# Down product of a mixture of experts: plain fp32, or three fp32r products of high and low parts

## The chip, the core and the metric

The kernel runs on one core of a Trainium2 chip (trn2). The metric is the device time of one launch in microseconds. Before the change it is 1712.46 us, the median of three runs (1706.33 to 1713.07). The profile used here is of one more execution, which took 1714.16 us.

## The reference

The program is one step of a two-layer decoder trunk for 576 token rows (512 of a prompt, 64 of samples) with a width of 1024. Each layer is a token mixer, a layer norm, a mixture of experts, and a layer norm. The change concerns the experts only. There are 16 of them, each with an inner width of 256, and each token takes two:

```python
combine = jnp.sum(jax.nn.one_hot(top_idx, N_EXPERTS, dtype=jnp.float32) * top_w[..., None], axis=-2)
hg = jnp.einsum('ntd,edf->ntef', h, w_gate)
hu = jnp.einsum('ntd,edf->ntef', h, w_up)
act = jax.nn.silu(hg) * hu * combine[..., None].astype(h.dtype)
return jnp.einsum('ntef,efd->ntd', act, w_down)
```

All tensors are float32. For one expert the gate and up products are (rows x 1024) by (1024 x 512), the down product is (rows x 256) by (256 x 1024).

## The kernel before

The stage `experts` (line 1521) sorts the rows by expert into chunks of up to 128 rows; a chunk belongs to one expert. A layer has 14 fixed chunks (`STATIC`, written out one after the other) and then pairs of chunks in a hardware loop (`Fori`), whose number is read from a register. In the profiled execution each layer runs the loop once: 16 chunks a layer, 32 in all.

Every engine has its own instruction list and runs it in order; semaphores tie the lists together. In the text below, chunk n goes through these steps:

- SP loads the expert's gate/up weights (2 MB, `load_gu`) and down weights (1 MB, `load_dw`) into rings of three slots. A slot is loaded again when the product that read it is done.
- POOL gathers the chunk's rows with an indirect DMA, two chunks ahead, and scatters the output rows. Both go through its one queue.
- ACT (`gate_up_high`, L1719) casts the gate/up weights to fp32r, the high part, in four pieces of 128x1024. DVE (`gate_up_low`, L1866) subtracts that from the weights, which leaves the low part, in place. The rows are transposed on PE (L1646), and ACT and DVE split them in the same way (`rows_high` L1724, `rows_low` L1932).
- PE (`gate_up`, L1662 to L1664) forms the product of each of 8 blocks of 128 in three fp32r products: high by high, low by high, high by low. That is 24 matmuls of 512 columns.
- ACT computes a tanh (L1728), DVE two products (`hidden`, L1939 and L1941), which makes silu(gate) times up. PE transposes this hidden tile in two pieces (L1670), ACT copies it to `hidT` (`hidden_copy`, L1732).
- PE forms the down product D(n) (`down`, L1681): four matmuls of 512 columns in plain fp32, from `hidT` and the weights as loaded. ACT copies the two output halves out of PSUM (`output_copy`, L1739 and L1740).

The fixed chunks are software-pipelined. In step n, PE's list has gate_up(n), the hidden transposes of n-1, the row transposes of n+1, and D(n-1). ACT's has gate_up_high(n+1), hidden_copy(n-1), rows_high of n+1, tanh(n), output_copy(n-1). DVE's has gate_up_low(n+1), rows_low of n+1, hidden(n). The looped pair is not pipelined like that: PE's list has gate_up, the next rows' transposes, the hidden transposes and D of the same chunk, and ACT casts both chunks' gate/up weights ahead of the first tanh.

Of the kernel before, what the change touches and what calls it, by code (L numbers as in the profile page):

```python
# [14 lines left out]
F32 = mybir.dt.float32  # L15
# [1505 lines left out]
def experts(k):  # L1521
# [7 lines left out]
    dw_in = [sem(f"down_in{n}") for n in range(RING_E)]  # L1529
    idx_ready, x_in = sem("idx_ready"), [sem("rows_in_a"), sem("rows_in_b")]  # L1530
    w_hi, w_lo = sem("gate_up_high"), sem("gate_up_low")
    xt_done, xt_hi, xt_lo = sem("rowsT_done"), sem("rowsT_high"), sem("rowsT_low")
    gu_done, tanh_ready, silu_ready, h_ready = sem("gate_up_done"), sem("gate_tanh_ready"), sem("silu_ready"), sem("hidden_ready")
    ht_done, ht_out, dn_done, y_out = sem("hiddenT_done"), sem("hiddenT_out"), sem("down_done"), sem("y_out")
# [5 lines left out]
    with ExitStack() as outer:  # L1540
# [5 lines left out]
        with ExitStack() as ctx:  # L1546
# [2 lines left out]
            S3 = [128, NTT, E]  # L1549
            gu, guL = two_types(nc, ctx, "gate_up", [128, RING_E, 4096])  # L1550
            guH = [t[:, :, :].rearrange("p a t -> p (a t)")[:, 0:4096] for t in (k.oT_low, k.xT_low)]
            dw = sb("down", [128, RING_E, 2048])
            NTAB = MAXCH + 2
            table = sb("slot_table", [128, 2, NTAB], I32)
            idx = [sb("row_idx_a", [128, 1], I32), sb("row_idx_b", [128, 1], I32)]
# [2 lines left out]
            xTH, xTL = sb("rowsT_high", [128, KT_D, 128], F32R), sb("rowsT_low", [128, KT_D, 128], F32R)  # L1558
            tgt = [sb("gtanh_a", [128, FE]), sb("gtanh_b", [128, FE])]
            h1 = [sb("hid_a", [128, FE]), sb("hid_b", [128, FE])]  # L1560
            hT = sb("hidT", [128, 2, 128])
            with ExitStack() as routing:
                def sr(name, shape, dt=F32):
                    return routing.enter_context(nc.sbuf_tensor(name, shape, dt))
# [13 lines left out]
                lane = sr("lane", [128, 2, NTT])  # L1578
                unused = sr("slot_unused", [128, 2, NTAB])
            y = [sb("y_a", [128, D]), sb("y_b", [128, D])]  # L1580
            block = ctx.enter_context(nc.Block())

            XB, GB, HB, YB = 0, 2, 4, 5
# [38 lines left out]
            def _(pe):  # L1622
# [50 lines left out]
                def down(ch, first=False):  # L1673
                    if not first:

                        pe.wait_ge(y_out, ch.n)
                    pe.wait_ge(ht_out, ch.n + 1)
                    pe.wait_ge(dw_in[ch.slot], ch.nth * 16)
                    for n in range(2):
                        for f in range(2):  # L1680
                            last = pe.matmul(ps[:, YB + n, :], hT[:, f, :],  # L1681
                                             dw[:, ch.slot, f * D + n * 512:f * D + (n + 1) * 512],
                                             start=(f == 0), stop=(f == 1))
                    last.then_inc(dn_done, 1)

                pe.wait_ge(x_in[0], 16)
# [18 lines left out]
            @block.scalar  # L1705
            def _(act):
                act.wait_ge(k.lg_done, NTT)
                act.wait_ge(ex_clear, 1)
                act.activation(ex[:, 0:NT, :], ps[:, LOGITS, 0:NT * E].rearrange("p (i e) -> p i e", i=NT), ACT.Exp, scale=-1.0)
                act.activation(ex[0:NS, NT, :], ps[0:NS, LOGITS, NT * E:NTT * E], ACT.Exp, scale=-1.0).then_inc(ex_ready, 1)  # L1710

                def gate_up_high(ch, early=False):
                    act.wait_ge(gu_in[ch.slot], ch.nth * 16)
                    if not early:

                        act.wait_ge(gu_done, ch.n - 1)
                    for q in range(PIECES):
                        cols = slice(q * PW, (q + 1) * PW)
                        act.copy(guH[ch.side][:, cols], gu[:, ch.slot, cols]).then_inc(w_hi, 1)  # L1719

                def rows_high(count):
                    act.wait_ge(xt_done, count)
                    for h in range(2):
                        act.copy(xTH[:, 4 * h:4 * h + 4, :], ps[:, XB + h, :].rearrange("p (a t) -> p a t", a=4)).then_inc(xt_hi, 1)  # L1724

                def gate_tanh(ch):
                    act.wait_ge(gu_done, ch.n + 1)
                    act.activation(tgt[ch.side][:, :], ps[:, GB + ch.side, 0:FE], ACT.Tanh, scale=0.5).then_inc(tanh_ready, 1)  # L1728

                def hidden_copy(ch):  # L1730
                    act.wait_ge(ht_done, ch.n + 1)
                    act.copy(hT[:, :, :], ps[:, HB, 0:256].rearrange("p (a t) -> p a t", a=2)).then_inc(ht_out, 1)  # L1732

                def output_copy(ch, early=False):
                    act.wait_ge(dn_done, ch.n + 1)
                    if not early:

                        act.wait_ge(y_stored[ch.side], ch.half * 16)
                    act.copy(y[ch.side][:, 0:512], ps[:, YB, :])  # L1739
                    act.copy(y[ch.side][:, 512:1024], ps[:, YB + 1, :]).then_inc(y_out, 1)  # L1740

                gate_up_high(fixed_chunk(0), True)
                rows_high(1)
                for n in range(STATIC):
                    if n + 1 < STATIC:
                        gate_up_high(fixed_chunk(n + 1), n + 1 < 2)
                    if n:
                        hidden_copy(fixed_chunk(n - 1))
                    rows_high(n + 2)
                    gate_tanh(fixed_chunk(n))  # L1750
                    if n:
                        output_copy(fixed_chunk(n - 1), n - 1 < 2)
                hidden_copy(fixed_chunk(STATIC - 1))
                output_copy(fixed_chunk(STATIC - 1))
                with act.Fori(0, pairs(act)) as p:
                    two = [looped_chunk(p, a) for a in range(2)]
                    gate_up_high(two[0])
                    for a in range(2):
                        if a == 0:
                            gate_up_high(two[1])  # L1760
                        gate_tanh(two[a])
                        rows_high(two[a].n + 2)
                        hidden_copy(two[a])
                        output_copy(two[a])
# [46 lines left out]
            def _(dve):  # L1811
# [117 lines left out]
                def rows_low(count):  # L1929
                    for h in range(2):  # L1930
                        dve.wait_ge(xt_hi, count * 2 - 1 + h)
                        dve.tensor_tensor(xTL[:, 4 * h:4 * h + 4, :], ps[:, XB + h, :].rearrange("p (a t) -> p a t", a=4),  # L1932
                                          xTH[:, 4 * h:4 * h + 4, :].bitcast(F32), ALU.subtract).then_inc(xt_lo, 1)

                def hidden(ch):
                    tg = tgt[ch.side][:, :]
                    dve.wait_ge(tanh_ready, ch.n + 1)

                    dve.scalar_tensor_tensor(tg, tg, 1.0, ps[:, GB + ch.side, 0:FE], ALU.add, ALU.mult).then_inc(silu_ready, 1)  # L1939
                    dve.wait_ge(silu_ready, ch.n + 1)  # L1940
                    dve.tensor_tensor(h1[ch.side][:, :], tg, ps[:, GB + ch.side, FE:2 * FE], ALU.mult).then_inc(h_ready, 1)  # L1941

                rows_low(1)
                for n in range(STATIC):
                    if n + 1 < STATIC:
                        gate_up_low(fixed_chunk(n + 1))
                    rows_low(n + 2)
                    hidden(fixed_chunk(n))
                with dve.Fori(0, pairs(dve)) as p:
                    two = [looped_chunk(p, a) for a in range(2)]  # L1950
                    gate_up_low(two[0])
                    for a in range(2):
                        if a == 0:
                            gate_up_low(two[1])
                        hidden(two[a])
                        rows_low(two[a].n + 2)

        with ExitStack() as ctx:  # L1958
            yg = ctx.enter_context(nc.sbuf_tensor("y_rows", [128, NTT, 2, D], F32))
# [159 lines left out]
```

## Time and profile before

| | |
|---|---|
| time of the profiled execution | 1714.16 us |
| its span in the trace | 1712.1 us |
| PE busy (matmuls) | 1448.5 us (85%) |
| DVE busy | 808.1 us (47%) |
| ACT busy | 636.2 us (37%) |
| L1681 PE, down products, 256 rows | 115.7 us, 594 ns each |
| L1719 ACT casts and L1866 DVE subtractions | 128 each; DVE 74.6 and 74.5 us |
| granted PE clock, mean | 0.908 of full |

Engines are PE (matrix), DVE (vector), ACT (scalar), POOL and SP. The busy times are sums over the whole span and hide the stages. The experts' stage runs from about 585 to 810 us in the first layer and from about 1439 to 1660 us in the second. In a timeline row, "x4" merges four instructions in a row, the second number is the time from the first one's start to the last one's end, and what stands in brackets is the idle time ahead and what ended it. Matmul rows overlap: each lasts longer than the distance to the next start.

### The profile page before, as it was taken

The page shows a single profiled execution, that of the slowest core. Times are in us where ns is not written, and L with a number is a line of the kernel's source. Part 1 is how long each engine was busy: PE and PEld are TensorE (multiplying, and loading weights), DVE is VectorE, ACT ScalarE, POOL GpSimd, SP SyncE. Part 2 cuts the span into 40 slices and gives each one's busy share as a digit, 9 for nine tenths or more (in the row PEclk, how much of TensorE's full clock was granted, in tenths as well). Part 3 has the DMA queues.
Part 4 walks back from the last instruction along what each step waited for, and adds up shares of the span by engine and source line. Part 5 has one row for each costly group of instructions (what it writes and reads, how often), then busy time and mean ns, then how long its engine had stood idle before and what let it go on. Part 6 is the DMA issues. An engine that isn't in the chain of part 4 may idle for free. (4 is left out here: it accounts for less than half of the span.)

```text
span 1712.1 us, 23212 instructions
## 1 busy us (share of the span) xinstructions
PE 1448.5 (85%) x9076; PEld 1191.6 (70%) x9076; DVE 808.1 (47%) x1252; ACT 636.2 (37%) x1172; POOL 210.6 (12%) x200
## 2 busy tenths in 40 slices
PE   5899998999999569996278999979999995699952
PEld 4697665999997556664166976659999875466631
DVE  2133666433334466653722246664333345666537
ACT  2242477322221226653223325772222312266532
POOL 0002000000001411111500110000000024011215
PEclk9999899999999669998588998989999996699985
DMA  7424301222230359982443243012222304599724
GB/s 237 128 69 144 99 2 65 70 83 84 93 125 26 153 207 362 353 292 93 164 145 115 63 144 99 2 65 84 80 84 83 124 25 183 199 363 350 284 94 150
DMA packets 71296, 239.13 MB, mean 140 GB/s; under 512 B 27947, under 2 KB 36025, under 8 KB 61517
## 3 DMA queue, kind: packets, MB, share of 16 engines
q1 hardware_dynamic: 61388, 218.41, 36.5%
q0 software_dynamic: 9792, 19.17, 3.2%
q8 instruction: 74, 1.21, 0.3%
q14 instruction: 42, 0.34, 0.1%
HBM read 224.00 MB, written 34.22 MB: 151 GB/s over the span
## 5 line engine op out<-in xcount | busy, mean ns | idle before, releaser
L1310 PE MATMUL ps<-xT_high,w_high 128*128 128x288 f32 x768 | 229.8, 299 | 17.8 <-DVE w_ring_low L1429 17.8
L1311 PE MATMUL ps<-xT_low,w_high 128*128 128x288 f32 x768 | 228.2, 297 | 0.0
L1312 PE MATMUL ps<-xT_high,w_ring_low 128*128 128x288 f32 x768 | 227.2, 296 | 0.0
L463 PE MATMUL ps<-z_w_high_part,oT_low 128*128 128x454 f32 (+1 forms) x320 | 122.1, 382 | 50.2 <-DVE z_w_ring_low L923 34.5
L1310 PEld LDWEIGHTS ps<-xT_high,w_high 128*128 128x128 f32 x768 | 146.2, 190 | 19.9 <-DVE w_ring_low L1429 19.5
L1312 PEld LDWEIGHTS ps<-xT_high,w_ring_low 128*128 128x128 f32 x768 | 146.7, 191 | 0.0
L1311 PEld LDWEIGHTS ps<-xT_low,w_high 128*128 128x128 f32 x768 | 146.7, 191 | 0.0
L1409 ACT ACTIVATE tanh_gate<-ps 128x576 f32<-128x576 f32 x48 | 31.3, 653 | 304.1 <-PE ps L1312 304.1
L1188 POOL TENSOR_SCALAR ln_rs<-ln_mv 128x1 f32<-128x1 f32 (+1 forms) x20 | 18.2, 912 | 852.3 <-DVE ln_mv L1182 852.0
L923 DVE TENSOR_TENSOR z_w_ring_low<-z_w_ring,z_w_high_part 128x908 fp32r<-128x908 f32 (+1 forms) x40 | 44.1, 1103 | 164.8 <-ACT z_w_high_part L770 164.8
L464 PE MATMUL ps<-z_w_ring_low,oT_low 128*128 128x454 f32 (+1 forms) x320 | 120.8, 377 | 0.0
L465 PE MATMUL ps<-z_w_high_part,xT_low 128*128 128x454 f32 (+1 forms) x320 | 120.6, 377 | 0.0
L1681 PE MATMUL ps<-down,hidT 128*128 128x512 f32 x256 | 115.7, 594 | 5.2 <-ACT hidT L1732 2.7
L1228 PE MATMUL ps<-const,x 128*128 128x128 f32 (+1 forms) x160 | 30.3, 359 | 99.2 <-POOL x L1219 82.7
L1457 DVE SCALAR_TENSOR_TENSOR branch_part<-tanh_gate,ps 128x576 f32<-128x576 f32 x32 | 24.1, 754 | 180.1 <-ACT tanh_gate L1409 180.1
L1664 PE MATMUL ps<-gate_up_low,rowsT_high 128*128 128x512 f32 x256 | 103.7, 405 | 0.0
L463 PEld LDWEIGHTS ps<-z_w_high_part,oT_low 128*128 128x128 f32 (+1 forms) x320 | 58.7, 184 | 60.4 <-DVE z_w_ring_low L923 34.7
L1228 PEld LDWEIGHTS ps<-const,x 128*128 128x128 f32 (+1 forms) x160 | 24.8, 197 | 105.6 <-POOL x L1219 86.7
L1866 DVE TENSOR_TENSOR gate_up_low<-gate_up,oT_low 128x1024 fp32r<-128x1024 f32 x64 | 74.6, 1223 | 44.3 <-ACT oT_low L1719 44.2
L1429 DVE TENSOR_TENSOR w_ring_low<-w_ring,w_high 128x1280 fp32r<-128x1280 f32 (+2 forms) x56 | 85.7, 1530 | 18.6 <-ACT w_high L1391 17.1
L1866 DVE TENSOR_TENSOR gate_up_low<-gate_up,xT_low 128x1024 fp32r<-128x1024 f32 x64 | 74.5, 1224 | 33.9 <-ACT xT_low L1719 33.6
L1199 ACT ACTIVATE x<-x,ln_shift,ln_rs 128x1024 f32<-128x1024 f32 (+1 forms) x20 | 24.8, 1241 | 171.2 <-POOL ln_shift L1192 171.2
(326 smaller groups left out, 3319.5 us busy)
## 6 DMA issues: line engine op xcount, KB each, us to landing
gate_up<-in_we SPq DMA_DIRECT2D x32, 2048.0 KB, 10.3
down<-in_we SPq DMA_DIRECT2D x32, 1024.0 KB, 9.1
w_ring<-in_wm SPq DMA_DIRECT2D x32, 640.0 KB, 4.1
z_w_ring<-in_wtm SPq DMA_DIRECT2D x32, 454.0 KB, 3.7
w_ring<-in_wm SPq DMA_DIRECT2D x16, 768.0 KB, 4.5
y_rows<-expert_rows SPq DMA_DIRECT2D x8, 1024.0 KB, 8.3
w<-in_w SPq DMA_DIRECT2D x2, 2048.0 KB, 8.0
sel_pages<-in_sel_pages SPq DMA_DIRECT2D x32, 128.0 KB, 2.1
```

The source lines that it names most:

```text
L463: pe.matmul(out, w[0], x[0], start=first, stop=False)
L464: pe.matmul(out, w[0], x[1], start=False, stop=False)
L465: return pe.matmul(out, w[1], x[0], start=False, stop=last)
L923: return dve.tensor_tensor(low, src, high.bitcast(F32), ALU.subtract)
L1228: last = pe.transpose(k.ps[:, 6 + kk // 4, kk % 4 * 128:kk % 4 * 128 + rows], k.x[0:rows, i, kk * 128:(kk + 1) * 128], k.ident[0:rows, 0:r ...
L1310: pe.matmul(out, w[0], x[0], start=first, stop=False)
L1311: pe.matmul(out, w[0], x[1], start=False, stop=False)
L1312: return pe.matmul(out, w[1], x[0], start=False, stop=last)
L1429: return dve.tensor_tensor(low, src, high.bitcast(F32), ALU.subtract)
L1664: last = pe.matmul(out, xTH[:, kk, :], guL[:, ch.slot, cols], start=False, stop=(kk == KT_D - 1))
L1681: last = pe.matmul(ps[:, YB + n, :], hT[:, f, :], dw[:, ch.slot, f * D + n * 512:f * D + (n + 1) * 512], start=(f == 0), stop=(f == 1))
L1866: dve.tensor_tensor(guL[:, ch.slot, cols], gu[:, ch.slot, cols], guH[ch.side][:, cols].bitcast(F32), ALU.subtract).then_inc(w_lo, 1)
```

## The change

The down weights are split into high and low parts like the gate/up weights, and so is the transposed hidden tile. D(n) is then twelve fp32r matmuls of 512 columns instead of four fp32 ones. ACT casts the down weights in two pieces of 128x1024 into one of two new buffers (`down_high`), DVE subtracts them in place (`down_low`); the hidden copy becomes a cast, and DVE subtracts that too (`hidden_low`). D(n) waits for the low parts. The new buffers lie over memory that the routing used, so that ACT waits for `plan_ready` ahead of its first cast of chunk 1. Loads, gathers, gate/up products and outputs are as they were.

```diff
             guH = [t[:, :, :].rearrange("p a t -> p (a t)")[:, 0:4096] for t in (k.oT_low, k.xT_low)]
-            dw = sb("down", [128, RING_E, 2048])
+            dw, dwL = two_types(nc, ctx, "down", [128, RING_E, 2048])
             NTAB = MAXCH + 2
...
-            hT = sb("hidT", [128, 2, 128])
+            hTH, hTL = sb("hidT_high", [128, 2, 128], F32R), sb("hidT_low", [128, 2, 128], F32R)
...
+            dwH = [sb("down_high_a", [128, 2048], F32R), sb("down_high_b", [128, 2048], F32R)]
...
                         pe.wait_ge(y_out, ch.n)
-                    pe.wait_ge(ht_out, ch.n + 1)
-                    pe.wait_ge(dw_in[ch.slot], ch.nth * 16)
-                    for n in range(2):
-                        for f in range(2):
-                            last = pe.matmul(ps[:, YB + n, :], hT[:, f, :],
-                                             dw[:, ch.slot, f * D + n * 512:f * D + (n + 1) * 512],
-                                             start=(f == 0), stop=(f == 1))
+                    pe.wait_ge(ht_lo, ch.n + 1)
+                    for f in range(2):
+                        pe.wait_ge(d_lo, ch.n * 2 + (f + 1))
+                        for n in range(2):
+                            cols = slice(f * D + n * 512, f * D + (n + 1) * 512)
+                            pe.matmul(ps[:, YB + n, :], hTH[:, f, :], dwH[ch.side][:, cols], start=(f == 0), stop=False)
+                            pe.matmul(ps[:, YB + n, :], hTL[:, f, :], dwH[ch.side][:, cols], start=False, stop=False)
+                            last = pe.matmul(ps[:, YB + n, :], hTH[:, f, :], dwL[:, ch.slot, cols], start=False, stop=(f == 1))
                     last.then_inc(dn_done, 1)
...
                 def hidden_copy(ch):
                     act.wait_ge(ht_done, ch.n + 1)
-                    act.copy(hT[:, :, :], ps[:, HB, 0:256].rearrange("p (a t) -> p a t", a=2)).then_inc(ht_out, 1)
+                    act.copy(hTH[:, :, :], ps[:, HB, 0:256].rearrange("p (a t) -> p a t", a=2)).then_inc(ht_out, 1)
+
+                def down_high(ch, early=False):
+                    act.wait_ge(dw_in[ch.slot], ch.nth * 16)
+                    if not early:
+
+                        act.wait_ge(dn_done, ch.n - 1)
+                    for f in range(2):
+                        cols = slice(f * D, (f + 1) * D)
+                        act.copy(dwH[ch.side][:, cols], dw[:, ch.slot, cols]).then_inc(d_hi, 1)
...
                 gate_up_high(fixed_chunk(0), True)
                 rows_high(1)
+                act.wait_ge(plan_ready, 1)
                 for n in range(STATIC):
                     if n + 1 < STATIC:
                         gate_up_high(fixed_chunk(n + 1), n + 1 < 2)
+                    down_high(fixed_chunk(n), n < 2)
                     if n:
                         hidden_copy(fixed_chunk(n - 1))
                     rows_high(n + 2)
@@ -1758,6 +1772,7 @@
                     for a in range(2):
                         if a == 0:
                             gate_up_high(two[1])
+                        down_high(two[a])
                         gate_tanh(two[a])
                         rows_high(two[a].n + 2)
                         hidden_copy(two[a])
...
+                def down_low(ch):
+                    for f in range(2):
+                        cols = slice(f * D, (f + 1) * D)
+                        dve.wait_ge(d_hi, ch.n * 2 + (f + 1))
+                        dve.tensor_tensor(dwL[:, ch.slot, cols], dw[:, ch.slot, cols], dwH[ch.side][:, cols].bitcast(F32),
+                                          ALU.subtract).then_inc(d_lo, 1)
+
+                def hidden_low(ch):
+                    dve.wait_ge(ht_out, ch.n + 1)
+                    dve.tensor_tensor(hTL[:, :, :], ps[:, HB, 0:256].rearrange("p (a t) -> p a t", a=2),
+                                      hTH[:, :, :].bitcast(F32), ALU.subtract).then_inc(ht_lo, 1)
...
                 for n in range(STATIC):
                     if n + 1 < STATIC:
                         gate_up_low(fixed_chunk(n + 1))
+                    if n:
+                        hidden_low(fixed_chunk(n - 1))
                     rows_low(n + 2)
                     hidden(fixed_chunk(n))
+                    down_low(fixed_chunk(n))
+                hidden_low(fixed_chunk(STATIC - 1))
                 with dve.Fori(0, pairs(dve)) as p:
                     two = [looped_chunk(p, a) for a in range(2)]
                     gate_up_low(two[0])
                     for a in range(2):
+                        down_low(two[a])
                         if a == 0:
                             gate_up_low(two[1])
                         hidden(two[a])
                         rows_low(two[a].n + 2)
+                        hidden_low(two[a])
```

Two places in the lists move. The first is ACT's list in the fixed chunks, before the change: four gate/up casts (to `oT_low` or `xT_low`, whose memory holds the high parts), then the hidden copy, the rows' casts, tanh, and the output copies (`y_a`, `y_b`).

```order
L1719 CAST xT_low<-gate_up 128x1024 x4
L1732 COPY hidT<-ps 128x256
L1724 CAST rowsT_high<-ps 128x512 x2
L1728 ACTIVATE gtanh_a<-ps 128x256
L1739 COPY y_b<-ps 128x512
L1740 COPY y_b<-ps 128x512
```

And after it:

```order
L1722 CAST xT_low<-gate_up 128x1024 x4
L1744 CAST down_high_a<-down 128x1024 x2
L1735 CAST hidT_high<-ps 128x256
L1727 CAST rowsT_high<-ps 128x512 x2
L1731 ACTIVATE gtanh_a<-ps 128x256
L1751 COPY y_b<-ps 128x512
L1752 COPY y_b<-ps 128x512
```

Between the gate/up casts of the next chunk and the hidden cast stand two casts of the down weights.

The second place is DVE's list in the looped pair, from the end of the first chunk's gate/up low parts on. ISA and REGISTER_ALU rows set addresses. Before:

```order
L1865 ISA
L1866 TENSOR_TENSOR gate_up_low<-gate_up,xT_low 128x1024
L1865 REGISTER_ALU
L1866 TENSOR_TENSOR gate_up_low<-gate_up,xT_low 128x1024
L1865 REGISTER_ALU
L1866 TENSOR_TENSOR gate_up_low<-gate_up,xT_low 128x1024
L1865 REGISTER_ALU
L1866 TENSOR_TENSOR gate_up_low<-gate_up,xT_low 128x1024
L1939 SCALAR_TENSOR_TENSOR gtanh_a<-gtanh_a,ps 128x256
L1941 TENSOR_TENSOR hid_a<-gtanh_a,ps 128x256
```

After:

```order
L1954 TENSOR_TENSOR down_low<-down,down_high_a 128x1024
L1953 REGISTER_ALU
L1954 TENSOR_TENSOR down_low<-down,down_high_a 128x1024
L1880 ISA
L1881 TENSOR_TENSOR gate_up_low<-gate_up,xT_low 128x1024
L1880 REGISTER_ALU
L1881 TENSOR_TENSOR gate_up_low<-gate_up,xT_low 128x1024
L1880 REGISTER_ALU
L1881 TENSOR_TENSOR gate_up_low<-gate_up,xT_low 128x1024
L1880 REGISTER_ALU
L1881 TENSOR_TENSOR gate_up_low<-gate_up,xT_low 128x1024
L1966 SCALAR_TENSOR_TENSOR gtanh_a<-gtanh_a,ps 128x256
```

The second chunk's gate/up low parts, and with them the first chunk's hidden products (`gtanh_a`, `hid_a`), now stand behind the first chunk's down low parts.

## Rows read from the trace of the kernel before

**Rows 1.** Busy time by stretch, D(0) to D(12) of each layer.
```profile
core 0: us, PE busy (x) PEld busy (x) DVE busy (x) ACT busy (x) POOL busy (x), PEclk, DMA share, GB/s
...
641.47:765.38 123.91, 121.08 (x506) 84.82 (x505) 75.77 (x92) 75.41 (x116) 24.35 (x24) 1.00 0.91 336
...
1494.65:1619.95 125.30, 121.71 (x507) 84.79 (x505) 75.74 (x92) 75.40 (x116) 24.35 (x24) 1.00 0.89 333
```

**Rows 2.** Timeline, PE, one chunk of layer one (start, us, engine, line, operation).
```profile
682.83 3.60 PE L1681 MATMUL ps<-down,hidT 128*128 128x512 f32 x8
...
691.32 0.39 PE L1663 MATMUL ps<-oT_low,rowsT_low 128*128 128x512 f32 x1
...
691.55 0.39 PE L1664 MATMUL ps<-gate_up_low,rowsT_high 128*128 128x512 f32 x1
...
692.00 1.03 PE L1646 MATMUL ps<-const,rows_b 128*128 128x128 f32 x8
...
692.87 3.60 PE L1681 MATMUL ps<-down,hidT 128*128 128x512 f32 x8
```

**Rows 3.** Timeline, ACT, the same chunk.
```profile
686.46 0.59 ACT L1739 COPY y_a<-ps 128x512 f32<-128x512 f32 x1 [2.07 <-PE ps L1681]
...
687.42 3.90 ACT L1719 CAST xT_low<-gate_up 128x1024 fp32r<-128x1024 f32 x4
...
692.20 0.37 ACT L1732 COPY hidT<-ps 128x256 f32<-128x256 f32 x1 [0.87 <-PE ps L1670]
...
696.50 0.59 ACT L1739 COPY y_b<-ps 128x512 f32<-128x512 f32 x1 [2.07 <-PE ps L1681]
```

**Rows 4.** Timeline, PE: first down product, a row wait, last two down products.
```profile
641.47 3.60 PE L1681 MATMUL ps<-down,hidT 128*128 128x512 f32 x8
...
681.90 1.09 PE L1646 MATMUL ps<-const,rows_a 128*128 128x128 f32 x8 [1.00 <-DMA rows_a<-x_rows,slot_table]
...
1619.95 3.60 PE L1681 MATMUL ps<-down,hidT 128*128 128x512 f32 x8
...
1625.03 3.67 PE L1681 MATMUL ps<-down,hidT 128*128 128x512 f32 x8 [1.27 <-ACT y_a L1740]
```

**Rows 5.** Timeline, ACT, DVE and PE: looped pair of layer one, then two.
```profile
775.18 3.89 ACT L1719 CAST oT_low<-gate_up 128x1024 fp32r<-128x1024 f32 x4
...
778.97 3.88 ACT L1719 CAST xT_low<-gate_up 128x1024 fp32r<-128x1024 f32 x4
...
786.34 0.42 DVE L1939 SCALAR_TENSOR_TENSOR gtanh_a<-gtanh_a,ps 128x256 f32<-128x256 f32 x1 [0.90 <-ACT gtanh_a L1728]
...
1632.32 0.50 PE L1662 MATMUL ps<-oT_low,rowsT_high 128*128 128x512 f32 x1 [3.61 <-DVE gate_up_low L1866]
...
1633.75 3.89 ACT L1719 CAST xT_low<-gate_up 128x1024 fp32r<-128x1024 f32 x4
...
1635.58 4.63 DVE L1866 TENSOR_TENSOR gate_up_low<-gate_up,xT_low 128x1024 fp32r<-128x1024 f32 x4
...
1640.13 0.42 DVE L1939 SCALAR_TENSOR_TENSOR gtanh_a<-gtanh_a,ps 128x256 f32<-128x256 f32 x1
...
1640.58 0.42 DVE L1941 TENSOR_TENSOR hid_a<-gtanh_a,ps 128x256 f32<-128x256 f32 x1
...
1641.19 1.29 DVE L1932 TENSOR_TENSOR rowsT_low<-ps,rowsT_high 128x512 fp32r<-128x512 f32 x2 [0.20 <-ACT rowsT_high L1724]
...
1642.16 3.69 PE L1681 MATMUL ps<-down,hidT 128*128 128x512 f32 x8 [0.67 <-ACT hidT L1732]
```

**Rows 6.** Timeline, DVE, in the static chunks.
```profile
635.69 0.42 DVE L1941 TENSOR_TENSOR hid_a<-gtanh_a,ps 128x256 f32<-128x256 f32 x1
...
688.51 4.66 DVE L1866 TENSOR_TENSOR gate_up_low<-gate_up,xT_low 128x1024 fp32r<-128x1024 f32 x4 [2.80 <-ACT xT_low L1719]
...
1622.42 0.42 DVE L1941 TENSOR_TENSOR hid_b<-gtanh_b,ps 128x256 f32<-128x256 f32 x1
```

**Rows 7.** Busy time by stretch, two microseconds behind the gap of 3.61.
```profile
1634.00:1636.00 2.00, 2.00 (x6) 1.55 (x5) 2.00 (x3) 2.00 (x3) 0.33 (x1) 0.50 0.41 154
```

**Rows 8.** DMA loads of the down weights, 640 to 770 us.
```profile
DMA to landing us min/median/max: 4.9/9.0/9.7
```


## What the change will do: the prediction

> **What bounds the kernel now.** I read the busy time by stretch first. In the two stretches in which the experts' static chunks run (from the first down product of a layer, D(0), to the thirteenth, D(12)) PE is busy 121.08 of 123.91 us and 121.71 of 125.30, DVE and ACT about 75.8 and 75.4, and DMA engines 0.91 and 0.89 [rows 1]. So PE sets the pace there, and DMA is near its own limit. Then the timeline of one chunk. PE runs 24 gate/up products 0.229 us apart, the two transposes of the hidden rows, eight transposes of the next rows, and D: eight rows in 3.60 us, since each of the four fp32 products shows as two [rows 2]. The period is 10.04 us (682.83 to 692.87). ACT in that period: output copies, four gate/up casts in 3.90, a wait, the hidden copy of 0.37, rows casts and tanh, and a wait for D [rows 3]. ACT is never what PE waits for. The reader is to see the gap between the end of the casts (687.42 + 3.90 = 691.32) and the hidden copy at 692.20: 0.87 us is all the room in front of that copy.
>
> Between D(0) and D(12) lie 12 periods, 120.5 us at 10.04; the trace has 123.91 and 125.30 [rows 1]. The other 3.4 and 4.8 us are waits for gathered rows (one row of these shows 1.00 us), while the DMA engines are nearly full [rows 4].
>
> **What the change removes on PE.** D becomes twelve products at the gate/up pace: 11 x 0.229 + 0.39 = 2.91 us where 3.60 stood, 0.69 saved a chunk [rows 2]. 32 chunks (256 rows of D in the trace, 8 each): 22 us, if PE alone mattered.
>
> **What it adds, static part.** Per chunk ACT gets two casts of 128x1024, and the hidden copy becomes a cast; DVE gets two subtractions of 128x1024 and one of 128x256. None of these has a row, but each has a twin of its shape. Casts start 3.79/4 = 0.947 apart (775.18 to 778.97), low parts 4.55/4 = 1.137 apart (1635.58 to 1640.13) [rows 5]; the small subtraction with a PSUM operand I take as the hidden product, 0.42 [rows 6]. Busy sums per period would be 6.3 + 1.9 = 8.2 on ACT and 6.3 + 2.3 + 0.4 = 9.0 on DVE, both under PE's 10.04 - 0.69 = 9.35. By the sums it fits. By the order it does not: the down casts stand before the hidden cast on ACT, which is in order, and D now also waits for the hidden low part.
>
> The chain from one D's end to the next: hand-over 0.03 (696.47 to 696.50), output copies 0.96 (686.46 to 687.42), six casts 6 x 0.947 = 5.68, hidden cast 0.37, hidden low 0.42, D 2.91: 10.37, and three hand-overs between engines, 0.15 in all. One such is seen: the first cast starts at 687.42, takes 3.90 - 3 x 0.947 = 1.06, and DVE starts 0.03 behind its end, at 688.51 [rows 3, 6]. Together 10.5, against PE's own 9.35 and the 10.04 of before. Bounds: 10.4 with bare hand-overs, 10.65 if each costs 0.1 more.
>
> PE then idles about a microsecond ahead of D. That idle time covers late rows: the row waits of 3.4 and 4.8 us fall mostly into it, as the transposes of the rows stand in front of D. I count them as absorbed (bounds: all absorbed, none absorbed = 8.2 more). So D(0) to D(12), end to end: 11 x 10.5, and one short period without gate/up casts, where the hidden cast comes 5.8 after D's end as now (686.43 to 692.20): 5.8 + 0.37 + 0.42 + 0.1 + 2.91 = 9.6. Sum 125.1, against 123.91 (+1.2) and 125.30 (-0.2).
>
> Start of the stretch: DVE ends the first hidden product at 635.69 + 0.42 = 636.11. Now down(0)'s low parts (2.27) and chunk 2's (4.55) come before the hidden low part: D(0) starts at 636.11 + 2.27 + 4.55 + 0.42 + 0.1 = 643.45 instead of 641.47, +2.0, less 0.69: +1.3 per layer [rows 4, 6]. The first casts also wait for the plan now; the first rows are gathered by the same table and arrive later, so nothing. End of the stretch: D(13) waits for down(13)'s low parts, which follow hidden(13) on DVE. In layer two's times: 1622.42 + 0.42 + 2.27 + 0.42 + 0.1 = 1625.63, D(13) ends 2.91 later at 1628.54. D(12), whose transposes end just ahead of the 1619.95 of before, starts at about 1620.2 and ends at 1623.1. From end to end 5.4, against 1628.70 - 1623.55 = 5.15: +0.3 [rows 4, 6].
>
> Static: layer one 1.3 + 1.2 + 0.3 = 2.8, layer two 1.3 - 0.2 + 0.3 = 1.4. Together 4.2.
>
> **The looped pair.** Each layer runs it once (16 chunks: 14 static, one pair). Here nothing is covered. ACT casts both chunks' gate/up in a row; now DVE does down(14)'s low parts ahead of chunk 15's gate/up low parts, and these wait for ACT's down casts, which stand behind chunk 15's casts. Layer two: chunk 15's casts start at 1633.75, the first down cast starts at 1633.75 + 3.79 = 1637.54 and ends at 1638.60; DVE then does two down and four gate/up low parts, 6 x 1.137 = 6.82, so hidden(14) starts at 1645.42, where it started at 1640.13: +5.3. Layer one by the same steps: 778.97 + 3.79 + 1.06 + 6.82 = 790.64 against 786.34: +4.3 [rows 5]. Behind hidden(14) the hidden low part also stands behind the rows' low parts: 0.87 (1640.13 to 1641.00) + 1.29 + 0.42 + 0.1 = 2.7 from hidden's start to D, where it was 1640.13 to 1642.16 = 2.03: +0.65, and D gives back 0.69, so nothing on balance. The second chunk of the pair has the same two terms and nothing else.
>
> The stall leaves PE idle for five to six microseconds before D(14). Before G(14) it now idles 3.61 us, and the granted clock soon after is 0.50, which is 1.2 of 2.4 GHz [rows 5, 7]. D(14) at that level costs 2.75 more; part of it may run at full level, or gate/up(15) may catch some: I take 2.0 per layer (bounds 0 and 3). The looped pair: 4.3 + 5.3 + 4.0 = 13.6.
>
> **Sum.** 4.2 + 13.6 = 17.8. The profiled execution took 1714.16 us (span 1712.1, 2.1 around it), the median of the three timed runs is 1712.46. 1714.16 + 17.8 = 1732.
>
> **Rivals.**
> Faster: PE stays the bound. The 0.87 us ahead of the hidden copy, and ACT's 2.07 ahead of the output copy [rows 3], swallow the 1.9 us of casts, and 0.69 a chunk is gained: 32 x 0.69 = 22, 1692; with DMA at 0.9 rather half of it. It decides at 0.87 us: if the down casts add less than that ahead of the hidden cast. They add 1.9, with no other work in between, so 0.05. The Trainium skill (Perfetto Trace Analysis, "Identifying the Most-Contended Engine") says to optimise first the engine with the highest occupancy; by that rule, with PE at 98% of the stretch and both helpers far under, this rival would be the forecast. The rows above speak against it, as they show a chain through ACT and not an occupancy.
>
> Loop stall or period smaller: bare hand-overs (10.4) give -2 over 22 periods, no clock loss -4, so 1726; a bit less and it touches no change. 0.2. For it: PE's idle time in the loop is split by the transposes of hidden(14). Against: a 3.61 us gap was enough.
>
> Row waits stay: the DMA engines are at 0.9 and the period hardly changes, so the gathers come late by more than PE's new idle time: +8, 1740. 0.13. Against: the lone row waits are about 1 us, the room is 1.0 plus the 0.5 by which the period grows.
>
> Something is late that I take as covered: the down weights are wanted by ACT a period earlier than by PE. Loads are sent at D(n-3)'s end and wanted 10.5 + 1.0 + 3.8 = 15.3 us later; the longest landing in the stretch is 9.7 [rows 8]. Or PE's microsecond of idle time a chunk lowers the clock: each D would cost 2.75 more, 22 x 2.75 = 60, 1790. A wait of 1.00 stands in a stretch whose mean clock is 1.00 [rows 1, 4]. Both together 0.05.
>
> **Numbers.** Forecast 0.57 (its own range 1727 to 1738), the others as above. 0.5% is 8.6 us, and less than that a measurement can hardly tell from none. Faster 0.05; within 0.5% (up to 1721) 0.08, from the small end of the second rival; slower 0.87. Range 1722 to 1745: lower end all small values, upper end period 10.65 (+3), all row waits (+8).
>
> **What would show it.** In the changed trace: starts of D about 10.5 apart in the stretches, never near 9.4; ACT's hidden cast directly behind the down casts, without the 0.87 gap, and named as the one that ends the wait of DVE's hidden low part; a PE wait near 1 us ahead of D, put down to DVE's hidden low part; row waits nearly gone. In the pair: hidden(14) some 5 us later behind six low parts, and the granted clock under 1 near D(14). It is wrong if PE has no wait ahead of D (then the first rival), or if the stretch D(0) to D(12) is over 128 us.

## The result, and the profile after

The changed kernel takes 1734.68 us (median of four runs, 1728.24 to 1739.24), the one before 1709.39 (four runs, 1704.9 to 1713.07). The ratio is 1.0146, 95% interval 1.0101 to 1.0192: slower by 1.5%, as forecast in kind, with 1732 as the number. The profiled execution of the changed kernel is its fastest run, 1728.24 us (span 1725.8), 14.1 over the profiled one of before.

From the trace I read the experts' stage in stretches, each measured between starts of instructions. D(n) is the down product of chunk n, G(n) the gate/up product; the stage starts with DVE's first memset of the routing (`ex`). The two numbers are layers one and two:

| stretch, us | before | after | difference |
|---|---|---|---|
| stage start to D(0) | 56.06, 56.17 | 56.99, 56.89 | +0.9, +0.7 |
| D(0) to D(12) | 123.91, 125.30 | 126.86, 126.88 | +3.0, +1.6 |
| D(12) to D(13) | 5.09, 5.08 | 5.34, 5.34 | +0.3, +0.3 |
| D(13) to D(14), looped pair | 17.91, 17.13 | 22.33, 22.08 | +4.4, +5.0 |
| D(14) to D(15) | 11.70, 11.70 | 13.89, 14.01 | +2.2, +2.3 |
| D(15) to the last output copy | 4.21, 4.22 | 5.10, 5.03 | +0.9, +0.8 |
| sum | 218.88, 219.60 | 230.51, 230.23 | +11.6, +10.6 |

Both layers together: +22.3 us. The medians differ by 25.3, the profiled executions only by 14.1. The 8 us between 22.3 and 14.1 are in stages that the change doesn't touch: from the last output copy of layer one to the start of layer two's experts it is 634.19 us before and 626.33 after. Most of that goes with the granted clock of the one execution: its mean over this stretch is 0.906 before and 0.914 after, which is 5.7 us of full-speed time, and in the 80 us that begin 160 us behind that copy it is 0.92 in one and 1.00 in the other. The rest stays open; two runs below, both with a mean of 0.914 there, still differ by 2 us (626.14 and 628.23). Stretches by time in before, then after (busy us by engine, granted clock, DMA share, GB/s):

```profile
964.29:1044.29 80.00, 77.15 (x518) 63.12 (x517) 33.07 (x77) 19.77 (x51) 13.55 (x6) 0.92 0.34 114
```
```profile
975.07:1055.07 80.00, 76.92 (x568) 60.08 (x567) 38.52 (x86) 24.04 (x65) 13.55 (x6) 1.00 0.34 113
```

So the table is a better measure of the change than the difference of two executions.

**The static part.** Busy times D(0) to D(12), answering to [rows 1]:

```profile
641.55:768.41 126.86, 115.58 (x553) 94.08 (x553) 107.96 (x128) 94.52 (x138) 24.33 (x24) 1.00 0.88 326
1498.29:1625.17 126.88, 115.51 (x552) 94.03 (x553) 107.80 (x128) 94.71 (x138) 26.59 (x24) 1.00 0.87 326
```

PE has less to do (115.6 for 121.1 us) and is idle more, DVE goes from 75.8 to 108. One period in the timelines of PE, ACT and DVE, answering to [rows 2, 3] and [rows 6] (start, duration, instructions, idle time and who ended it):

```profile
682.10 1.04 PE L1648 MATMUL ps<-const,rows_a 128*128 128x128 f32 x8
684.16 0.47 PE L1684 MATMUL ps<-down_high_a,hidT_high 128*128 128x512 f32 x1 [1.03 <-issue]
```
```profile
688.18 3.91 ACT L1722 CAST xT_low<-gate_up 128x1024 fp32r<-128x1024 f32 x4
691.98 2.00 ACT L1744 CAST down_high_a<-down 128x1024 fp32r<-128x1024 f32 x2
693.87 0.38 ACT L1735 CAST hidT_high<-ps 128x256 fp32r<-128x256 f32 x1
...
698.36 0.59 ACT L1752 COPY y_b<-ps 128x512 f32<-128x512 f32 x1
```
```profile
689.28 4.66 DVE L1881 TENSOR_TENSOR gate_up_low<-gate_up,xT_low 128x1024 fp32r<-128x1024 f32 x4 [0.81 <-ACT xT_low L1722]
694.28 0.42 DVE L1959 TENSOR_TENSOR hidT_low<-ps,hidT_high 128x256 fp32r<-128x256 f32 x1 [0.35 <-ACT hidT_high L1735]
```

On ACT the hidden cast (693.87) follows the down casts (691.98) directly; the 0.87 us of [rows 3] are gone. DVE's hidden low part waits for it, then PE starts D at 694.81, 0.11 behind its end. The waits of PE in the stretch:

```profile
PE ps L1684 <- issue: 11.2, 11, 1.0
PE ps L1684 <- DVE hidT_low L1959: 1.7, 1, 1.7
```

About a microsecond ahead of each D, and no row wait is left: the lines of [rows 4] have no answer here. The view says "issue", which names nothing. That it is the hidden low part is read from the rows above: D starts 0.11 us behind its end, and D waits for that semaphore in the code.

**The looped pair.** ACT, DVE and PE in layer two, answering to [rows 5]:

```profile
1638.32 3.89 ACT L1722 CAST xT_low<-gate_up 128x1024 fp32r<-128x1024 f32 x4
1642.12 2.00 ACT L1744 CAST down_high_a<-down 128x1024 fp32r<-128x1024 f32 x2
```
```profile
1643.19 2.36 DVE L1954 TENSOR_TENSOR down_low<-down,down_high_a 128x1024 fp32r<-128x1024 f32 x2 [2.94 <-ACT down_high_a L1744]
1645.47 4.63 DVE L1881 TENSOR_TENSOR gate_up_low<-gate_up,xT_low 128x1024 fp32r<-128x1024 f32 x4
1650.01 0.42 DVE L1966 SCALAR_TENSOR_TENSOR gtanh_a<-gtanh_a,ps 128x256 f32<-128x256 f32 x1
...
1652.07 0.42 DVE L1959 TENSOR_TENSOR hidT_low<-ps,hidT_high 128x256 fp32r<-128x256 f32 x1
```
```profile
1650.94 0.69 PE L1672 MATMUL ps<-const,hid_a 128*128 128x128 f32 x2 [5.79 <-DVE hid_a L1968]
1652.59 0.77 PE L1684 MATMUL ps<-down_high_a,hidT_high 128*128 128x512 f32 x1 [0.96 <-issue]
...
1668.35 0.63 PE L1684 MATMUL ps<-down_high_b,hidT_high 128*128 128x512 f32 x1
```

DVE does six low parts (1643.19 to 1650.01) ahead of the hidden products of chunk 14, hidden(14). The granted clock ahead of D(14), and in the middle of D(15):

```profile
1650.00:1652.00 2.00, 0.69 (x2) 0.29 (x2) 1.97 (x5) 0.34 (x1) 0.00 (x0) 0.50 0.00 0
1668.00:1670.00 2.00, 2.00 (x6) 1.58 (x5) 0.00 (x0) 0.00 (x0) 0.00 (x0) 0.50 0.00 0
```

### The profile page after: what moved, and what is told of

The parts are those of the page before. It is cut to its first block and busy times, and to the rows that moved or that the text cites. A ratio compares the mean times of both kernels' runs of the same rounds, so it can differ in the third digit from the quotient of the medians.

```text
span 1725.8 us, 23662 instructions
## 1 busy us (share of the span) xinstructions
PE 1430.9 (83%) x9204; PEld 1212.5 (70%) x9204; DVE 893.2 (52%) x1348; ACT 692.0 (40%) x1236; POOL 214.7 (12%) x200
## 5 line engine op out<-in xcount | busy, mean ns | idle before, releaser
L465 PE MATMUL ps<-z_w_high_part,xT_low 128*128 128x454 f32 (+1 forms) x320 | 121.1, 379 | 0.0
L1429 DVE TENSOR_TENSOR w_ring_low<-w_ring,w_high 128x1280 fp32r<-128x1280 f32 (+2 forms) x56 | 85.7, 1530 | 17.8 <-ACT w_high L1391 16.3
L1058 DVE TENSOR_REDUCE row_max<-ps 128x2 f32<-128x1024 f32 (+3 forms) x76 | 60.8, 802 | 54.0 <-PE ps L626 42.6
L770 ACT CAST z_w_high_part<-z_w_ring 128x908 fp32r<-128x908 f32 (+1 forms) x40 | 35.4, 885 | 131.6 <-PE ps L465 68.5
```

Source lines behind the costliest of these rows:

```text
L465: return pe.matmul(out, w[1], x[0], start=False, stop=last)
L1058: dve.tensor_reduce(mx[:, m % 3, :], ps[:, bank:bank + 2, 0:w], AX.X, ALU.max, negate=True).then_inc(max_ready, 1)
L1429: return dve.tensor_tensor(low, src, high.bitcast(F32), ALU.subtract)
```

## Experiments

The stretch numbers in this section are read like those of the table. "Orders" are changes of place alone: the same instructions, other positions in the engines' lists.

**One down cast less.** In `down_high`, and both users take the first half's high part:

```diff
-                    for f in range(2):
-                        cols = slice(f * D, (f + 1) * D)
-                        act.copy(dwH[ch.side][:, cols], dw[:, ch.slot, cols]).then_inc(d_hi, 1)
+                    act.copy(dwH[ch.side][:, 0:D], dw[:, ch.slot, 0:D]).then_inc(d_hi, 2)
```

> Leaves out the cast of the second half of the down weights; its low part is taken against the first half's high part, so the numbers of D are wrong in that half. DVE and PE do as much as in the changed kernel. Chain theory (ACT's down casts stand between the gate/up casts and the hidden cast): one cast less is 0.95 us less per period, 10.65 falls to 9.7 in the static chunks where no rows are late; late rows come back, so that D(0) to D(12) lands between 116 and 123 us instead of 126.9. Load theory (DVE, busy 109 of 128 us, or DMA sets the period): D(0) to D(12) stays at 126 to 127, as neither has less to do.

Measured: D(0) to D(12) 124.0 and 123.5 us, smallest distance 10.21. The period falls though DVE, PE and the loads have the same to do, so the load theory is out. But it falls by 0.43, not by 0.95, and the stretch ends at or just above the upper end of the expected 116 to 123. ACT's list and DVE's list:

```profile
663.03 1.06 ACT L1742 CAST down_high_b<-down 128x1024 fp32r<-128x1024 f32 x1
663.99 0.37 ACT L1735 CAST hidT_high<-ps 128x256 fp32r<-128x256 f32 x1
```
```profile
660.34 4.67 DVE L1879 TENSOR_TENSOR gate_up_low<-gate_up,oT_low 128x1024 fp32r<-128x1024 f32 x4 [0.73 <-ACT oT_low L1722]
664.93 0.41 DVE L1957 TENSOR_TENSOR hidT_low<-ps,hidT_high 128x256 fp32r<-128x256 f32 x1
```

The hidden cast ends at 664.36, and DVE's hidden low part starts only at 664.93, right behind the fourth gate/up low part. A second chain lies 0.43 us under the first: output copies, first gate/up cast, four low parts on DVE, hidden low part.

**The same casts, later.** In the fixed chunks:

```diff
-                    down_high(fixed_chunk(n), n < 2)
                     if n:
                         hidden_copy(fixed_chunk(n - 1))
                     rows_high(n + 2)
                     gate_tanh(fixed_chunk(n))
+                    down_high(fixed_chunk(n), n < 2)
...
-                        gate_up_low(fixed_chunk(n + 1))
+                        gate_up_low(fixed_chunk(n + 1), (0, 1, 2))
                     if n:
                         hidden_low(fixed_chunk(n - 1))
+                    if n + 1 < STATIC:
+                        gate_up_low(fixed_chunk(n + 1), (3,))
```

> All the work of the changed kernel, in another order in the fixed chunks: ACT does the hidden cast, rows casts and tanh ahead of the down casts, DVE does the hidden low part ahead of the last gate/up low part. Chain theory: smallest distance of two D's falls from 10.65 to 9.7 or 9.8; with late rows D(0) to D(12) is 118 to 124 us per layer, total 6 to 16 us under the changed kernel. Load theory: DVE has 9.1 us of work a period as before, so 10.65 stays and the total is within 3 us of the changed kernel.

Measured: 1730.70 us, ratio to before 1.0138 (1.0119 to 1.0158); D(0) to D(12) 124.34 and 124.30, smallest distance 9.71. The total is 4.0 under the changed kernel's, less than the 6 to 16 expected. The chain is opened (9.71 for 10.65), and late rows eat most of it: these are PE's waits in layer one's stretch.

```profile
PE ps L1648 <- DMA rows_b<-x_rows,slot_table: 6.0, 4, 1.7
PE ps L1648 <- DMA rows_a<-x_rows,slot_table: 2.7, 4, 0.9
```

One in layer two even cost clock: 2.45 us of waiting for rows, then D's matmuls 0.43 apart and 0.63 long. D(13) to D(14) also grew, to 23.68 and 23.45 us, since D(13) itself ran partly at the lower clock (its first and last matmul 4.19 and 3.76 us apart, where the changed kernel has 2.64).

```profile
1532.97 1.09 PE L1648 MATMUL ps<-const,rows_b 128*128 128x128 f32 x8 [2.45 <-DMA rows_b<-x_rows,slot_table]
...
1534.87 0.63 PE L1684 MATMUL ps<-down_high_b,hidT_high 128*128 128x512 f32 x1
```

**The static part alone.** The looped pair keeps the plain fp32 product:

```diff
@@ looped pair, PE @@
-                        down(ch)
+                        down_plain(ch)
@@ looped pair, ACT @@
-                        down_high(two[a])
...
@@ looped pair, DVE @@
-                        down_low(two[a])
...
-                        hidden_low(two[a])
```

> The three fp32r down products only in the fixed chunks; the looped pair has the plain fp32 one, with no down casts. If the two parts add as the profile says (22.3 us in both expert stages, 15.6 of it in the looped pair): 15 to 16 us under the changed kernel, 6 to 7 over the one before. The rival that the static part carries the loss (period 10.65 against 10.04, 22 times, 13 us): only 9 to 10 us under the changed kernel.

Measured: 1718.01 us, ratio to before 1.0059 (1.0037 to 1.0082), 16.7 under the changed kernel's median (measured apart; the kernel before had 1708.69 and 1709.39 beside the two). D(0) to D(12) is 126.96 and 126.95, D(14) to D(15) 11.69 and 11.70. The looped pair carries two thirds of the loss. Over the kernel before it is 9.3 us, where 6 to 7 were expected; by its own stretches the two stages are 7.0 over.

**PE kept busy.** Behind the next rows' transposes of the looped pair's first chunk:

```diff
+                        if a == 0:
+                            for i in range(22):
+                                pe.matmul(ps[:, 7, :], guH[0][:, 0:128], guH[0][:, 512:1024], start=True, stop=True)
                         hidden_t(ch)
```

> 22 extra fp32r matmuls into an unused PSUM bank fill PE's idle time ahead of the hidden transposes in the looped pair's first half. Clock theory: the granted clock stays at 1.00, D(14) takes 3.0 instead of about 4.9 us, D(14) to D(15) falls from 13.9 and 14.0 to about 12.1, D(15) to the last output copy from 5.1 to 4.2 to 5.1. Rival (D is slow there because of its operands or its first wait, not the clock): 13.9 and 5.1 stay.

Measured: D(14) to D(15) 13.33 in layer one and 11.78 in layer two; D(15) to the last copy 3.54 and 5.10. Stretches of two microseconds (the first three at D(14) and D(15) of layer two, the last at D(14) of layer one), and PE's timeline in layer one:

```profile
1650.00:1652.00 2.00, 0.52 (x3) 0.32 (x4) 1.82 (x4) 0.37 (x1) 0.00 (x0) 1.00 0.00 0
1652.00:1654.00 2.00, 2.00 (x9) 1.64 (x10) 0.00 (x0) 0.00 (x0) 0.00 (x0) 1.00 0.00 0
1664.00:1666.00 2.00, 2.00 (x6) 1.54 (x6) 0.00 (x0) 0.00 (x0) 0.00 (x0) 0.50 0.00 0
...
798.00:800.00 2.00, 2.00 (x6) 1.58 (x5) 0.00 (x0) 0.00 (x0) 0.00 (x0) 0.50 0.00 0
```
```profile
787.86 5.28 PE L1707 MATMUL ps<-oT_low 128*128 128x512 f32 x22
794.12 0.44 PE L1672 MATMUL ps<-const,hid_a 128*128 128x128 f32 x2 [0.98 <-DVE hid_a L1971]
795.70 0.47 PE L1684 MATMUL ps<-down_high_a,hidT_high 128*128 128x512 f32 x1 [1.14 <-issue]
```

In layer two the clock stays at 1.00 through D(14) and the 2.2 us are gone. In layer one PE is kept busy until 793.14 and still the clock falls to 0.50 at about 797, in the middle of D(14), behind two idle times of 0.98 and 1.14 us with only two transposes between. So the clock explains the length of D(14) in both, but it was not held by filling the long gap alone. The same two short waits left it at 1.00 in layer two, so they can lower it and need not. D(15) behaves in the same way: 3.54 us to the last copy at 1.00 in layer one, 5.10 mostly at 0.50 in layer two.

**The looped pair in another order.**

```diff
@@ ACT @@
-                        if a == 0:
-                            gate_up_high(two[1])
                         down_high(two[a])
                         gate_tanh(two[a])
                         rows_high(two[a].n + 2)
                         hidden_copy(two[a])
+                        if a == 0:
+                            gate_up_high(two[1])
                         output_copy(two[a])
@@ DVE @@
                         down_low(two[a])
-                        if a == 0:
-                            gate_up_low(two[1])
                         hidden(two[a])
                         rows_low(two[a].n + 2)
                         hidden_low(two[a])
+                        if a == 0:
+                            gate_up_low(two[1])
```

> All the work of the changed kernel, the looped pair in another order: ACT does down(14)'s casts, tanh, rows casts and the hidden cast ahead of chunk 15's gate/up casts; DVE does down(14)'s low parts, hidden(14), the rows' and hidden low parts ahead of chunk 15's gate/up low parts. If the stall of 4.4 and 5.0 us ahead of D(14), and the lower clock behind it, come from that order: D(13) to D(14) falls from 22.3 and 22.1 to 17 to 18 us, D(14) to D(15) from 14 to 11 to 12, 13 to 17 us less in all, total 1718 to 1722. If it is the sheer work of the down split in the loop (casts 1.9, low parts 2.3 and 0.4 a chunk on the path), most stays: 1728 or more.

Measured: 1717.89 us, ratio to before 1.0042 (1.0016 to 1.0067); D(13) to D(14) 17.49 and 17.23, D(14) to D(15) 11.78 and 11.78. ACT's timeline shows tanh and the hidden cast ahead of the four casts of chunk 15, which run beside D(14) (its output copy starts at 1643.89):

```profile
1637.53 0.39 ACT L1731 ACTIVATE gtanh_a<-ps 128x256 f32<-128x256 f32 x1 [3.93 <-PE ps L1666]
...
1639.37 0.39 ACT L1735 CAST hidT_high<-ps 128x256 fp32r<-128x256 f32 x1
1639.63 3.92 ACT L1722 CAST xT_low<-gate_up 128x1024 fp32r<-128x1024 f32 x4
1643.89 0.59 ACT L1751 COPY y_a<-ps 128x512 f32<-128x512 f32 x1 [0.34 <-PE ps L1686]
```

The order was the cost. D(13) to D(15), both chunks' work of the split included, takes 29.3 and 29.0 us, where the kernel before took 29.6 and 28.8, so the work of the split in the loop costs nothing that can be seen there. D(15) to the last copy is 4.94 in layer one and 3.55 in layer two: in layer one the clock fell once more. The 8.5 us over the kernel before that are left are mostly the static part (6.7 by the table).

**Rows gathered earlier, without the change.** POOL's list in the fixed chunks, from the kernel before:

```diff
                     gather(n % 2, table[:, 0, n + 2:n + 3])
-                    if n:
-                        pool.wait_ge(y_out, n)
-                        scatter((n - 1) % 2, table[:, 1, n - 1:n])
+                    if n > 1:
+                        pool.wait_ge(y_out, n - 1)
+                        scatter(n % 2, table[:, 1, n - 2:n - 1])
...
```

> The kernel before, only that POOL issues the gather of the rows two chunks ahead before the scatter of older output rows, and so 5 to 6 us earlier. If the 3.4 and 4.8 us above 12 x 10.04 are late rows: D(0) to D(12) falls from 123.9 and 125.3 to 120.5 in both layers, total about 8 us down. If they show that the DMA engines are full (0.9 busy), the wait only moves (to the weights), and 123 to 125 stay.

Measured: 1699.81 us, ratio 0.9936 (0.9912 to 0.9960). PE is busy without a gap in both stretches, while the DMA engines move more than before. So the 3.4 and 4.8 us above 12 periods were late rows, and DMA was not near a limit, as the prediction read it:

```profile
642.52:762.92 120.40, 120.40 (x506) 84.87 (x505) 75.38 (x92) 75.48 (x116) 24.31 (x24) 1.00 0.91 348
1484.28:1604.70 120.42, 120.42 (x507) 84.89 (x506) 75.40 (x92) 75.46 (x116) 24.32 (x24) 1.00 0.91 347
```

**Fixed chunks' order and early gather.** Both edits above, on the changed kernel.

> The order of the second experiment in the fixed chunks, and the early gather. If only late rows keep D(0) to D(12) at 124.3 there: every distance is 9.72 and the sum 116.7. If the DMA engines are the floor, it stays above 121, with waits for gate/up weights or rows.

Measured: one run, 1713.13 us; D(0) to D(12) 116.63 and 116.62, each distance 9.71 to 9.75. The rows were late because of POOL's order, not because DMA was full.

**All three orders.**

> The change with all three orders: fixed chunks, looped pair, early gather. By the sum of the terms: D(0) to D(12) 116.7 instead of 126.9 (twice 10 us), the looped pair 13 to 17 us less in all: 1734.7 - 20 - 15 = 1700, 9 under the kernel before. If DMA is the floor: 1708 to 1712, the same as before.

Measured: 1695.64 us, ratio to before 0.9905 (0.9870 to 0.9940). D(0) to D(12):

```profile
640.57:757.20 116.63, 115.51 (x552) 94.00 (x553) 106.67 (x129) 96.33 (x141) 29.90 (x24) 1.00 0.93 356
1481.67:1598.28 116.61, 115.50 (x552) 93.99 (x553) 106.67 (x129) 96.36 (x141) 29.98 (x24) 1.00 0.93 357
```

**The orders without the split.** The early gather and the loop's new order on the kernel before, and the kernel with all orders again, on the same chip.

> The kernel before (plain fp32 down product) with the early gather, and with the looped pair in the new order (tanh, rows casts and hidden copy ahead of chunk 15's gate/up casts, on DVE likewise). It tells what the split itself is worth once no order stands in its way. Sum of terms: 120.4 us from D(0) to D(12) against 116.6 with the split; looped pair about equal. If the split is worth its 0.3 us per fixed chunk: this kernel is 5 to 9 us slower than the one with all orders. If the split is worth nothing even then: within 2 us.

> The kernel with the split and all three orders once more, on the same chip as the one before it in this list: 1693 to 1698, 5 to 9 us under it (or within 2 us, by the rival).

Measured: 1699.70 us (1698.10 to 1701.43), ratio to before 0.9939 (0.9918 to 0.9961), against 1696.99 (1692.10 to 1704.22), ratio 0.9932 (0.9910 to 0.9955). The two intervals overlap, so the run times leave open whether the split is worth anything. By the stretches of the two profiled executions, the experts' stages sum to 426.9 us without it and 423.0 with it, 3.9 us. D(0) to D(12) gives 3.8 a layer (120.4 against 116.6), D(13) to D(14) takes 1.5 of it back (16.9 against 18.4). My 5 to 9 us were too much. What came back is clock and not work. PE idles for 2.09 us ahead of D(13), which waits for its hidden low part, and then the granted clock is 0.50 (layer one, then two):

```profile
761.93 0.47 PE L1684 MATMUL ps<-down_high_b,hidT_high 128*128 128x512 f32 x1 [2.09 <-DVE hidT_low L1960]
...
763.00:765.00 2.00, 2.00 (x6) 1.54 (x5) 0.00 (x0) 0.00 (x0) 0.00 (x0) 0.50 0.88 317
...
1603.00:1605.00 2.00, 2.00 (x6) 1.53 (x5) 0.00 (x0) 0.00 (x0) 0.00 (x0) 0.50 0.94 377
```

D(13)'s first output copy starts 4.61 us behind its start, where it is 3.07 in the changed kernel, whose D(13) ran at full clock behind the same 2.08 us of idle time. Without these 1.5 us a layer the split would be worth about 7 us in the stages, an estimate from 3.9 + 2 x 1.54.

**The second chain.** The first experiment, with DVE's hidden low part ahead of the last gate/up low part, and the early gather.

> The first experiment (one down cast a chunk left out, ACT's order as in the changed kernel), with the early gather and, on DVE, the hidden low part ahead of the last gate/up low part. There the smallest distance stopped at 10.22, not 9.7. If it was DVE's order (four gate/up low parts ahead of the hidden low part: 1.06 + 4.6 behind the output copies): now 9.72. If ACT's chain of five casts was longer than its rows say: 10.2 stays.

Measured: D(0) to D(12) 116.58 in both layers, distances 9.70 to 9.75 (one run, 1715.32 us). So DVE's order held the first experiment at 10.22.

## Why the prediction was right

- **The chain through ACT** was right, and is shown by three runs (period 10.65, 10.22 with a cast less, 9.71 with the casts moved). Its size was at the bound: 10.65 for 10.5. The terms in the trace: D 3.07 to the output copy (2.91 + 0.03 forecast; its second matmul starts 0.31 behind the first, not 0.23, and the twelve starts span 2.63 us, not 2.52), casts 5.69 (5.68), hidden cast to hidden low 0.41 (0.40), hidden low to D 0.53 (0.54 with the hand-over), copies 0.95 (0.96). What the prediction did not see is how close the next chain lay: it checked DVE by its busy sum only, and its order binds 0.43 us below.
- **Late rows absorbed** was right: 12 periods are 11 x 10.65 + 9.71 = 126.86, the measured number in both layers, with nothing added by rows. The bound of +8.2 did not occur. The reading of the 3.4 and 4.8 us as late rows was right too (120.4 us with the early gather); the reading beside it, that DMA was near its own limit, was wrong (348 GB/s there, 356 with all orders, for 336).
- **D(0)** came 0.9 and 0.7 later, not 2.0. DVE's list is as forecast (chunk 2's gate/up low parts ahead of the hidden low part), but chunk 0's gate/up product was shorter: the granted clock is 0.84 at 626 to 628 us, where it was 0.50 in the trace before, and DVE ends the first hidden product 49.8 and 49.7 us behind the stage's start instead of 50.7 and 50.8. I put this down to where the clock happened to rise and not to the change: the run with the static part alone, the same program up to there, has 57.84 for D(0) in layer one where the changed kernel has 56.99.
- **The stall in the looped pair** was right: from the start of chunk 14's casts to hidden(14) 15.47 us in both layers, 4.3 and 5.3 more than before, as forecast, and the run with the other order takes it away.
- **The clock** was mis-sized: 2.0 per layer forecast; D(14) to D(15) grew by 2.2 and 2.3 where 0.0 was the sum without clock, and D(15), for which I had allowed nothing, by 0.9 and 0.8 though its matmuls alone should have saved 0.7. That makes about 3.8 a layer. The runs confirm it: with all orders (second run, clock 1.00 from 779 to 794 us) the two stretches are 11.78 and 3.55, against 13.89 and 5.10, 3.7 less.
- **Sum.** Forecast 17.8 for both layers, the stages show 22.3. Counted between starts, as in the table, the forecast is 5.6 for the static part and 12.2 for the looped pair (each D(13) moves its saved 0.69 from one to the other); measured are 6.7 and 15.6. Two terms were too small by about 3.6 each: the clock, and the 12 periods, which grew by 3.0 and 1.6 where +1.2 and -0.2 stood. D(0) was too large by 2.4. So a part of the agreement is luck: D(0) offset two thirds of one miss, and the forecast was relative to one execution of 1714.16, which lay 4.8 above the later median, so that 1732 came nearer to 1734.68 than 17.8 did to 22.3.
- **The faster rival** did not occur: PE was the busiest engine at 98% of the stretch, got 5.5 us less to do, and the stretch grew by 3.0. Work taken from PE shortened the stretch only after the orders were changed: then 116.6 us with PE busy for 115.5. The rule of the Trainium skill (Perfetto Trace Analysis, "Identifying the Most-Contended Engine") names the engine with the highest occupancy as the one to optimise first; for TensorE it judges the headroom by MFU (the share of the peak arithmetic rate) and by the busy share of weight loads, not of matmuls. By weight loads too PE led in [rows 1], with 68% against 61% for DVE and for ACT, so the rule gives this rival either way, and this trace disagrees with it.

## What to carry to other kernels

When work is moved from the busiest engine to a helper, don't compare the helper's busy sum with the period: write down its list in order and ask what stands between the last thing it waits for and the first thing it releases. Do that for each helper, since the next chain can lie close below (here 0.43 us). A queue that does two jobs in turn (here POOL's scatter ahead of the gather) can look like full DMA engines; moving the urgent one first was worth 0.6% here without any change of the arithmetic. And before a stretch is put down to work that was added, look at the granted clock in it.

## What the runs showed of the hardware

- DMA engines that were 0.91 busy at 336 GB/s [rows 1] moved 356 to 357 GB/s at a share of 0.92 to 0.93 once rows and casts were in a better order. A share of 0.91 was no limit.
- The granted clock fell to 0.50 not only behind long idle times: in one trace it did so behind two idle times of 0.98 and 1.14 us with a pair of transposes between, after PE had been busy. In the static chunks, with 1.03 us idle ahead of each D and dense matmuls around it, it stayed at 1.00 for 127 us.
- The same idle time need not have the same effect. PE idles 2.08 to 2.09 us ahead of D(13) in both layers of every run with the split in the fixed chunks; in the changed kernel D(13) then runs at full clock (first to last matmul 2.64 us), in the second run with all orders at 0.50 for most of it (4.12 and 4.08 us).
- Two executions of the same untouched stages differ by 8 us (634.19 and 626.33), most of it with the clock (0.906 and 0.914). With such a difference between executions, a change under 0.5% has to be read from stretches or from medians of many runs, not from one execution's time.
